# Moving the steps of the samples' attention to later key units

**Trace summary.** How to read it: one execution, slowest core, us unless ns; L and a number is a source line. 1 busy time by engine, 2 the same in 40 slices (tenths; PEclk the granted TensorE clock), 3 DMA queues, 4 the chain that set the end, 5 groups by cost and what they waited for, 6 DMA issues and landing times.

```text
span 1171.3 us, 20048 instructions
## 1 busy us (share of the span) xinstructions
PE 1092.9 (93%) x6991; PEld 986.4 (84%) x6991; DVE 704.1 (60%) x1203; ACT 543.7 (46%) x860; POOL 300.1 (26%) x285
## 2 busy tenths in 40 slices
PE   6999979978999998897999999989999799999997
PEld 5999869666666665496999999979999799999996
DVE  4843643677777777548666663365564866665344
ACT  4337511256666666536444443343343544444324
POOL 8400123302677777134000000123003400000111
PEclk9989969988999999898999999989999899999998
DMA  7424200267998996542444443534445244444321
GB/s 228 158 101 149 73 1 1 98 223 259 304 305 307 303 308 219 177 150 72 143 143 143 143 148 130 175 96 143 144 144 153 72 143 147 159 156 157 127 87 46
DMA packets 120882, 182.59 MB, mean 156 GB/s; under 512 B 6224, under 2 KB 61615, under 8 KB 120750
## 3 DMA queue, kind: packets, MB, share of 16 engines
q1 hardware_dynamic: 118402, 174.61, 44.8%
q0 software_dynamic: 2416, 7.16, 2.1%
HBM read 176.12 MB, written 5.63 MB: 155 GB/s over the span
## 4 chain that ended last, share of the span: by engine, by line
PE 80%; DVE 12%; issue 4%; ACT 3%; DMA 1%; POOL 0%; DVEq 0%; SPq 0%; ACTq 0%; POOLq 0%
PE bank L1736 74%; PE bank L2051 4%; DVE kTl L1157 2%; DVE lo L1150 1%; DMA raw<-w_in_mix 1%; ACT hi L751 1%; DVE xres L1583 1%; DVE xres L1157 1%; DVE sbias L1458 1%; PE bank L2253 1%; DVE gs L1454 1%; DVE sbias L1449 1%; PE bank L2184 0%; DVE work L1157 0%; DVE xl L1590 0%
## 5 line engine op out<-in xcount | busy, mean ns | idle before, releaser
L1736 PE MATMUL bank<-xh,hi 128*128 128x320 f32 x1184 | 373.9, 316 | 24.4 <-DVE xl L1590 18.4
L1736 PE MATMUL bank<-xl,hi 128*128 128x320 f32 x1184 | 371.1, 313 | 0.0
L1736 PE MATMUL bank<-xh,lo 128*128 128x320 f32 x1184 | 370.9, 313 | 0.0
L1150 DVE TENSOR_TENSOR lo<-raw,hi 128x2048 fp32r<-128x2048 f32 x102 | 240.4, 2357 | 188.5 <-ACT hi L751 188.5
L751 ACT ACTIVATE hi<-raw 128x2048 fp32r (+2 forms) x124 | 217.9, 1757 | 120.6 <-PE bank L1736 118.3
L1736 PEld LDWEIGHTS bank<-xh,hi 128*128 128x128 f32 x1184 | 227.4, 192 | 28.4 <-issue 25.4
L1736 PEld LDWEIGHTS bank<-xl,hi 128*128 128x128 f32 x1184 | 227.3, 192 | 0.1
L1736 PEld LDWEIGHTS bank<-xh,lo 128*128 128x128 f32 x1184 | 226.9, 192 | 0.0
L1736 PE MATMUL bank<-hh,hi 128*128 128x320 f32 x416 | 129.4, 311 | 1.3 <-DVE hraw L1157 1.3
L1736 PE MATMUL bank<-hh,lo 128*128 128x320 f32 x416 | 128.5, 309 | 0.0
L1736 PE MATMUL bank<-hl,hi 128*128 128x320 f32 x416 | 128.5, 309 | 0.0
(11 more groups left out here) (394 smaller groups left out, 1562.7 us busy)
## 6 DMA issues: line engine op xcount, KB each, us to landing
raw<-w_up SPq DMA_DIRECT2D x44, 1024.0 KB
kring<-cache_k SPq DMA_DIRECT2D x88, 256.0 KB, 3.7
vring<-cache_v SPq DMA_DIRECT2D x84, 256.0 KB, 4.9
raw<-w_down SPq DMA_DIRECT2D x8, 2048.0 KB
raw<-w_in_mix SPq DMA_DIRECT2D x6, 2048.0 KB
raw<-cache_v SPq DMA_DIRECT2D x44, 256.0 KB, 5.0
raw<-cache_k SPq DMA_DIRECT2D x40, 256.0 KB, 3.5
raw<-w_in_sc SPq DMA_DIRECT2D x8, 1024.0 KB
```

What stands on the lines that cost most here:

```text
L1150: dve.tensor_tensor(lo[:, p], weight(n)[:, :, 256 * p:256 * p + 256], hi[:, p], ALU.subtract)\
L1736: return pe.matmul(out, lhsT, rhs, start=start, stop=stop, **kw)
```

**Old kernel.**

| what | value |
|---|---|
| median of three runs | 1171.61 us (1167.24 to 1173.54) |
| span of the profiled execution | 1171.3 us |
| PE busy over the span | 1092.9 us, 93% |
| DVE busy | 704.1 us, 60% |
| ACT busy | 543.7 us, 46% |
| POOL busy | 300.1 us, 26% |
| samples' attention (first key transpose to last value) | about 236 to 495 us |
| mean granted clock of TensorE | 0.956 of full speed |

**Reference program.**

```python
def moba_attend(q, k_all, v_all, pos0):        # q (B,T,H,DH); k_all, v_all hold positions 0..L-1
...
    k_mean = jnp.mean(kb.astype(jnp.float32), axis=3)            # mean key of each block of 256
...
    gate = jnp.einsum('bhtd,bhnd->bhtn', qh.astype(jnp.float32), k_mean)
    gate = jnp.where(jnp.arange(nb)[None, :] < own[:, None], gate, NEG_INF)
    n_sel = min(MOBA_TOPK, nb)                                   # 3 blocks of the past, and the own one
    _, sel = lax.top_k(gate, n_sel)
...
        logits = (jnp.einsum('bhqd,bhqrsd->bhqrs', qi.astype(jnp.float32), kg.astype(jnp.float32)) * scale
                  - slopes[:, None, None, None] * dist.astype(jnp.float32))
        logits = jnp.where(allowed, logits, NEG_INF)
        p = jax.nn.softmax(logits.reshape(bsz, h, qc, r * MOBA_BLOCK), axis=-1).reshape(logits.shape)
        return jnp.einsum('bhqrs,bhqrsd->bhqd', p, vg.astype(jnp.float32)).astype(q.dtype)
...
def trunk(x, pos0, past_kv, ...):              # run for the prompt, and for 8 samples with a paged cache
    for layer in range(DEPTH):                 # 2 layers: attention and delta rule, then a short convolution
        y = mix_even(...) if layer % 2 == 0 else shortconv_mix(...)
        x = layer_norm(DEEPNORM_ALPHA * x + y, ln_mix_g[layer], ln_mix_b[layer])
        y, ffc = conv_ffn(x, w_up[layer], ffn_conv_w[layer], ffn_c0[layer], w_down[layer])
        x = layer_norm(DEEPNORM_ALPHA * x + y, ln_ffn_g[layer], ln_ffn_b[layer])
```

**Modification.** Each step of a sample's scores gets a key unit of its own: the second bias at unit 0, the block sums at 1, the low bias at 2, the block scores at 3, the maxima at 4, the ranks at 5, the shifts at 6 (before: 0, 0, 0, 1, 1, 2, 3). The exponentials, the turn and what follows it come three units later, the products with the values and the splitting of the values four units later, the last ones three. GpSimd's program and the transfers are not edited.

```diff
--- before.py
+++ after.py
@@ -348,8 +348,8 @@
         ALL, VALL = NB * UNITS, NB * VUNITS
 
 
-        VALUES = {8: (1, 0), 10: (1, 1), 12: (1, 2), 14: (1, 3), 0: (2, 4), 2: (2, 5), 4: (2, 6), 5: (2, 7)}
-        ROUND_V = {3: (1, 0), 5: (1, 1), 8: (1, 2), 10: (1, 3), 12: (1, 4), 14: (1, 5), 0: (2, 6), 2: (2, 7)}
+        VALUES = {12: (1, 0), 14: (1, 1), 0: (2, 2), 2: (2, 3), 4: (2, 4), 6: (2, 5), 7: (2, 6), 8: (2, 7)}
+        ROUND_V = {7: (1, 0), 9: (1, 1), 12: (1, 2), 14: (1, 3), 0: (2, 4), 2: (2, 5), 4: (2, 6), 5: (2, 7)}
         LAST_V = VALL - VUNITS
         vhs = [vh[:, 0], vh[:, 1], vxh[:, :, :]]
         vls = [vl[:, 0], vl[:, 1], vxl[:, :, :]]
@@ -1007,15 +1007,15 @@
                     if b * UNITS + u + 2 < ALL:
                         kT_hi(b * UNITS + u + 2)
                     prompt(b * UNITS + u)
-                    if u == 4 and 1 <= b <= NB:
+                    if u == 7 and 1 <= b <= NB:
                         exponentials(b - 1)
-                    if u == 6 and 2 <= b:
+                    if u == 9 and 2 <= b:
                         out_rows(b - 2)
-                    if u == 7 and 1 <= b <= NB:
+                    if u == 10 and 1 <= b <= NB:
                         turned(b - 1)
                     if u in ROUND_V and 0 <= b - ROUND_V[u][0] < NB:
                         v_hi((b - ROUND_V[u][0]) * VUNITS + ROUND_V[u][1])
-                    if u == 10 and 2 <= b:
+                    if u == 13 and 2 <= b:
                         out_hi(b - 2)
                     if u == 13 and 1 <= b < NB - 1:
                         queries(b + 1)
@@ -1449,10 +1449,13 @@
                 dve.scalar_tensor_tensor(out=sbias[q, b % 2, 0:512], in0=bank[3 + pr][0:64, :], scalar=SCALE,
                                          in1=keyb[q, :], op0=ALU.mult, op1=ALU.add).then_inc(s["bias_hi"], 1)
 
-            def bias_lo(b, pr):
+            def block_sums(b, pr):
 
                 dve.tensor_reduce(gs[:, 2 * pr:2 * pr + 2], bank[3 + pr][:, :].rearrange("p (n k) -> p n k", n=2), AX.X, ALU.add)\
                    .then_inc(s["summed"], 1)
+
+            def bias_lo(b, pr):
+
                 dve.wait_ge(s["bias_hi"], 2 * b + (pr + 1))
                 q = slice(64 * pr, 64 * pr + 64)
                 dve.scalar_tensor_tensor(out=sbias[q, b % 2, 0:512], in0=bank[3 + pr][64:128, :], scalar=SCALE,
@@ -1464,7 +1467,7 @@
                                          in1=ownb[:, SMP - NT - NT * b:2 * SMP - NT - NT * b], op0=ALU.mult, op1=ALU.add)\
                    .then_inc(s["own_biased"], 1)
 
-            def maxima(c):
+            def block_scores(c):
                 dve.wait_ge(s["own_biased"], c + 1)
                 dve.tensor_reduce(bmax[:, NBLK:NBLK + 1], sbias[0:32, c % 2, 512:576], AX.X, ALU.max)
                 dve.wait_ge(s["summed"], 2 * c + 2)
@@ -1476,9 +1479,12 @@
                              glo_b[e].rearrange("p (r n) -> p r n", n=2),
                              gs[32 * e:32 * e + 32, :].rearrange("p (r n) -> p r n", n=2), ALU.add)
                 link(ins)
+                link(dve.tensor_copy(gm_b, gsum[:, :]))
+
+            def maxima(c):
                 dve.wait_ge(s["biased"], 2 * c + 2)
-                dve.tensor_reduce(bm[:, :], sbias[:, c % 2, 0:512].rearrange("p (n k) -> p n k", n=2), AX.X, ALU.max)
-                link(dve.tensor_copy(gm_b, gsum[:, :]))
+                dve.tensor_reduce(bm[:, :], sbias[:, c % 2, 0:512].rearrange("p (n k) -> p n k", n=2), AX.X, ALU.max).then_inc(s["row"], 1)
+                rows_made[0] += 1
 
             def ranks(c):
 
@@ -1533,25 +1539,32 @@
                     if 1 <= b <= NB:
                         if u == 0:
                             bias(b - 1, 1)
+                        if u == 1:
+                            block_sums(b - 1, 1)
+                        if u == 2:
                             bias_lo(b - 1, 1)
-                        if u == 1:
+                        if u == 3:
+                            block_scores(b - 1)
+                        if u == 4:
                             maxima(b - 1)
-                        if u == 2:
+                        if u == 5:
                             ranks(b - 1)
-                        if u == 3:
+                        if u == 6:
                             shifts(b - 1)
-                        if u == 7:
+                        if u == 10:
                             turned(b - 1)
-                        if u == 8:
+                        if u == 12:
                             reciprocals(b - 1)
                     if b < NB:
                         if u == 8:
                             bias(b, 0)
                         if u == 9:
+                            block_sums(b, 0)
+                        if u == 11:
                             bias_lo(b, 0)
                         if u == 15:
                             own_bias(b)
-                    if u == 10 and 2 <= b:
+                    if u == 13 and 2 <= b:
                         out_lo(b - 2)
                     if (b, u) == (NB - 1, 11):
                         split_lo(S_OUT, 0)
@@ -2121,14 +2134,14 @@
                     if n in PROMPT:
                         prompt(PROMPT[n])
                     if u in VALUES and 0 <= b - VALUES[u][0] < NB:
-                        if (b, u) == (1, 8):
+                        if (b, u) == (1, 12):
                             DV.wait(pe, "vol")
                         values((b - VALUES[u][0]) * VUNITS + VALUES[u][1])
-                    if u == 6 and 1 <= b <= NB:
+                    if u == 9 and 1 <= b <= NB:
                         if b == 1:
                             DV.wait(pe, "pol1")
                         turn(b - 1)
-                    if u == 9 and 2 <= b:
+                    if u == 12 and 2 <= b:
                         outputs_of(b - 2)
                     if u == 14 and b < NB:
                         if b == 0:
```

**After the run.** The kernel now needs 2.8% more time.

| kernel | median | runs | ratio to the kernel before, 95% interval |
|---|---|---|---|
| before | 1169.42 us (1164.29 to 1173.54) | 6 | |
| changed | 1200.62 us (1199.80 to 1202.28) | 6 | 1.0276 (1.0249 to 1.0302) |

The change costs 31 us. The profiled execution of the changed kernel has a span of 1200.5 us and took 1202.22 us.

The account below looks back on a forecast made before the run. TensorE was taken to set the pace in the samples' attention. Six samples at 4.1 us (24.6), less 1.6 for the second sample, plus 3 in the last round, made 26 us more: 1197 us, range 1185 to 1208.

Parts of the forecast that it names:

- The wait: Samples' attention: TensorE stands 3.8 us in each of six samples for the query low part that GpSimd makes.
- The lower clock behind it: TensorE's matmuls behind each of the six longer waits run at 1.2 instead of 2.4 GHz, costing some 1.9 us each.
- The gain of the spread: Samples' attention: spreading VectorE's burst of score work, one piece to a key unit, wins up to 1.6 us a sample.
- Six samples together: Wait plus lower clock less spread gain, 3.8 + 1.9 - 1.6 = 4.1 us for each of six samples: 24.6 us.
- The end of the stage: Last attention round: two more low parts of 2.40 us ahead of the turn, of which 3 us are counted.
- The other side: Query low part in time after all: seven samples gain 1.6 us each, 1163 us; chance of faster 0.03.
- the rival: Attention stage, named for the experiments: later values hold buffers, SyncE waits, transfers slow from about 305 to 260 GB/s; no chance given.

**Why the prediction was right.**

Forecast were 1197 us, in a range of 1185 to 1208; the changed kernel took 1200.62 us. The main cause of the 31 us is a wait that the change makes without touching its line. GpSimd prepares the query low part of a sample right behind the fifth value unit of the sample two earlier. The change moves that unit's conversion from key unit 12 of the preceding sample to key unit 0 of the very sample that needs the queries, behind the copy of one of its keys. So the sample's first score waited for a chain that its own transposes start. TensorE stood six times for 3.83 to 4.21 us, 23.3 us in all, and behind these waits its clock was at half, which cost another 14.0 us. The spread of VectorE's work gave back 11.4 us in the same six samples and some 2 us in the one before, and the end of the stage cost 7.6 us. In the changed kernel with the queries prepared two value units earlier, and nothing else altered, the time fell from 1200.62 to 1162.55 us.

Point by point:

- **The wait.** Forecast: 3.8 us for each of six samples, for a conversion of 1.05 us, a low part of 2.40 us and a query low part of 0.25 us that follow the sample's own transposes. Measured: 3.83 us in five of them and 4.21 in the first. The kernel before with only the query low part made late showed the same six waits, 23.0 us, and took 1190.51 us against 1167.52.
- **The lower clock behind it.** Forecast: 1.9 us a sample, read from a shorter wait in the kernel before. Measured: 2.3 us. For the same 912 matmuls of the six samples TensorE was busy for 168.46 us in the changed kernel, at a mean granted clock of 0.92, and for 154.51 us with the queries early, at 1.00. That is 13.95 us; the other 23.35 us of the 37.3 between the two are idle time, the six waits. No run held the wait and took the clock loss alone away.
- **The gain of the spread.** Forecast: 1.6 us a sample, TensorE's idle time of a round. It is real: with the queries early, a round in the middle takes 26.08 us where it took 27.68 before, and the second round fell by 2.1 us, already in the changed kernel.
- **Six samples together.** Forecast 24.6 us, measured 25.9 (168.84 to 194.70). Part of the closeness is luck: the clock cost 2.6 us more than forecast and the spread gained 1.8 us more, and these two largely cancel.
- **The end of the stage.** This is the term that was mis-sized: 3 us forecast for the two more low parts ahead of the last turn, 7.6 measured (28.29 to 35.88 us from the last own scores to the output projection). The two waits for GpSimd's low parts measure 1.80 and 1.18 us, so they were counted rightly. What was left out is the clock behind them: in the changed kernel it was at half (0.50) for 16.0 us from the second wait on, where the only such stretch in the same part of the kernel before lasted 5.6 us. From the last own scores to the output projection TensorE's idle time grew by 2.5 us and its busy time by 5.1 us; by an estimate from its busy time in the two half-clock stretches, (13.78 - 5.60) / 2, 4.1 us of that is the clock. With the queries early the end takes the same 35.92 us, so its cost belongs to the steps that the change moved later and not to the queries. Its parts were not told apart by a run.
- **The other side.** Forecast: if the queries came in time, 1163 us, 8.2 us under the kernel before. With the queries early the kernel took 1162.55 us, but the kernel before, timed beside it, took 1167.52, so it fell by 5.0 us (ratio 0.9961, 0.9937 to 0.9985). That the two times agree is luck. Of the parts, five of the six samples gained 1.3 to 1.6 us each, as forecast; the sixth gained 3.8, because a wait of 1.93 us and the half clock behind it went too; and the end cost 7.6 us in place of 3.

That the values hold their buffers longer, and so slow the transfers, was the rival. It falls: with the values as late and the queries early the transfers of the six samples ran at 307 GB/s, against 290 before the change and 247 with the waits in. The slower transfers were the result of the waits.

**What to carry to other kernels.**

When a schedule moves one kind of work, look for what else is chained to it by program order: a small step behind the fifth value unit on GpSimd carried a semaphore for TensorE that no line of the diff names. For each moved step, list what its engine does next and who waits for that, and compare the new place with the moment of need, in times from the trace. Price the clock behind a wait with the wait: at the end of the stage here 3.0 us of waits came with 16 us at half clock. A step that has to precede a round must not stand behind work of that round.

**What the runs showed of the hardware.**

The same wait was followed by different costs, within one kernel. In the changed kernel TensorE waited 3.83 us five times and 4.21 us once. The stretch of slow matmuls behind it (0.63 us in place of 0.39) lasted some 3 us behind one wait and over 5 us behind three others. In the kernel before with only the query low part late, it lasted some 3 to 6 us behind six waits of 3.82 or 3.83 us. Nor did the slow matmuls always begin at once: behind the wait that ended at 366.82 in the changed kernel the first one took 0.80 us, while behind the one that ended at 367.93 in the other kernel three ran at 0.40 to 0.50 us, and the durations rose only from 368.74 on.

Shorter waits went both ways. In the changed kernel with the query low part made one value unit earlier (1170.75 us) there were five waits of 0.4 us and one of 1.3 us, and the granted clock of the six samples stayed at 1.00. At the end of the stage of the changed kernel, waits of 1.80 and 1.18 us with 1 us of matmuls between them were followed by 16.0 us at half clock, and within these TensorE stood for another 2.18 us.
